# A two-layer hybrid decoder step on eight cores: the first weight casts tied to mixer stages, and the output projection moved between two turns

**Trace summary.** One profiled execution on the slowest core, in us unless ns is written; L12 is line 12 of the kernel. 1 busy time (PEld: TensorE's weight loads), 2 busy tenths in 40 slices (PEclk: granted clock), 3 DMA queues, 4 the chain that ended last, 5 costly groups with the idle time before them and its releaser, 6 DMA issues.

```text
span 1899.8 us, 28179 instructions; the slowest of 8 cores (1882.7 to 1899.8 us)
## 1 busy us (share of the span) xinstructions
PE 1646.8 (87%) x9238; PEld 814.6 (43%) x9238; DVE 854.5 (45%) x1796; ACT 712.2 (37%) x1314; POOL 154.3 (8%) x172
## 2 busy tenths in 40 slices
PE   4577952986989999999979997997999999999996
PEld 2233420543444444554434543443444444454442
DVE  3334510465246535564354635257253654434624
ACT  3134320431453226343444325431363435334432
POOL 1012100000011101011010101001010000000001
PEclk9788985998999999999989998998999999999998
DMA  9999997333187986997477977432355423533542
GB/s 189 213 138 197 196 166 89 97 104 96 50 265 159 195 159 180 208 228 135 133 226 164 216 150 218 161 117 81 116 152 193 151 92 129 209 126 111 189 155 90
DMA packets 103564, 296.51 MB, mean 156 GB/s; under 512 B 16960, under 2 KB 67040, under 8 KB 79328
## 3 DMA queue, kind: packets, MB, share of 16 engines
q1 hardware_dynamic: 49056, 238.72, 38.1%
q0 software_dynamic: 53664, 55.64, 25.1%
q10 hardware_dynamic: 704, 0.35, 0.1%
HBM read 325.46 MB, written 68.62 MB: 207 GB/s over the span
## 4 chain that ended last, share of the span: by engine, by line
PE 69%; DVE 8%; issue 7%; DMA 7%; ACT 4%; another core or an unknown queue 4%; POOL 1%; DVEq 0%; ACTq 0%; POOLq 0%; SPq 0%
PE pst L777 44%; PE pst L1027 22%; DMA s_fr<-w_in 2%; DMA s_row<-x 2%; DVE s_acc L1274 2%; DMA s_mr<-wc 1%; PE pst L1008 1%; PE pst L817 1%; ACT s_sring L1234 1%; DMA nap<-scr 0%; DVE s_hbuf L1562 0%; DMA s_row<-xp 0%; DVEq L435 0%; PE pst L826 0%
## 5 line engine op out<-in xcount | busy, mean ns | idle before, releaser
L777 PE MATMUL pst<-s_xbF,s_fr 128*128 128x512 bf16 (+1 forms) x2560 | 519.1, 357 | 8.4 <-ACT s_sring L1234 7.4
L1027 PE MATMUL pst<-s_fr,s_hbuf 128*128 128x512 bf16 x2176 | 503.5, 382 | 1.2 <-ACT s_hbuf L1237 1.0
L777 PEld LDWEIGHTS pst<-s_xbF,s_fr 128*128 128x128 bf16 x2560 | 232.5, 100 | 257.6 <-issue 38.0
L1234 ACT ACTIVATE s_sring<-pst 128x512 f32<-128x512 f32 x320 | 168.3, 530 | 419.1 <-PE pst L777 350.1
L1027 PEld LDWEIGHTS pst<-s_fr,s_hbuf 128*128 128x128 bf16 x2176 | 210.9, 98 | 243.8 <-issue 12.3
L777 PE MATMUL pst<-s_xbM,s_mr 128*128 128x512 bf16 (+3 forms) x1280 | 257.4, 351 | 19.1 <-DMA s_mr<-wc 7.8
L1569 DVE SCALAR_TENSOR_TENSOR s_acc<-s_acc,pst 128x512 f32<-128x512 f32 x204 | 139.2, 686 | 173.7 <-PE pst L1027 173.4
L777 PEld LDWEIGHTS pst<-s_xbM,s_mr 128*128 128x128 bf16 (+1 forms) x1280 | 114.5, 98 | 145.8 <-issue 34.9
L1562 DVE TENSOR_TENSOR s_hbuf<-s_sring 128x512 bf16<-128x512 f32 x120 | 73.4, 611 | 218.9 <-ACT s_sring L1234 218.9
L777 PE MATMUL pst<-s_mr,s_ymix 128*128 128x512 bf16 x544 | 127.3, 382 | 7.4 <-ACT s_ymix L1203 5.4
L817 PE MATMUL pst<-s_cmask,s_row 128*128 128x128 bf16 x272 | 25.5, 253 | 118.7 <-DMA s_row<-xp 64.4
(11 more groups left out here) (163 smaller groups left out, 1259.4 us busy)
## 6 DMA issues: line engine op xcount, KB each, us to landing
s_fr<-wc SPq DMA_DIRECT2D x128, 1024.0 KB, 7.2
s_mr<-wc SPq DMA_DIRECT2D x44, 1024.0 KB, 10.2
wc<-w_ff POOLq DMA_DIRECT2D x32, 1024.0 KB, 40.7
x<-s_acc SPq DMA_DIRECT2D x17, 512.0 KB, 8.6
s_acc<-x SPq DMA_DIRECT2D x17, 512.0 KB, 7.7
s_acc<-xp SPq DMA_DIRECT2D x16, 512.0 KB, 10.8
yp<-s_acc SPq DMA_DIRECT2D x16, 512.0 KB, 3.0
s_mr<-wc SPq DMA_DIRECT2D x7, 1056.0 KB, 10.6
```

What stands on the lines that cost most here:

```text
L777: ins = pe.e.matmul(out, lhsT, rhs, start=start and i == 0, stop=stop and i == len(pieces) - 1, **kw)
L1027: ins = pe.e.matmul(b.c(0, 512), hidden(k, q, hc, c * 128, 128), w.c(hc * 512, 512), start=hc == 0, stop=hc == 7)
L1234: act.e.activation(r.c(0, tn), bank("up", k, q, hc, t).c(0, tn), AF.Relu).then_inc(*free("up", k, q, hc, t))
```

**Starting point.**

| what | value |
|---|---|
| time, median | 1901.08 us |
| the profiled execution | 1901.34 us |
| its span (slowest core) | 1899.8 us |
| spans of the eight cores | 1882.7 to 1899.8 us |
| TensorE matmul busy | 1646.8 us (87%) |
| VectorE, ScalarE, GpSimd busy | 854.5, 712.2, 154.3 us |
| software DMA queue (GpSimd's) | 55.64 MB, 25.1% of 16 engines' span |
| hardware DMA queue q1 | 238.72 MB, 38.1% |

**Task.**

```python
def decoder_layer(x, hist_a, s0, hist_c, p):
    ...
    mix, new_a, new_s, new_c, v_rows = token_mixers(x, hist_a, s0, hist_c, w_in, ..., w_out)
    x = layer_norm(ALPHA * x + mix, ln1_g, ln1_b)
    h = jnp.square(jax.nn.relu(x @ w_ff1)) @ w_ff2
    x = layer_norm(ALPHA * x + h, ln2_g, ln2_b)
    return x, new_a, new_s, new_c, v_rows

def token_mixers(x, ...):
    z = x @ w_in                      # 1024 -> 2576 columns
    ...                               # A: short gated conv, B: gated linear attention,
    ...                               # C: conv31 + LayerNorm, D: gMLP gating with tril(d_ws)
    y = jnp.concatenate([y_a, y_b, y_c, y_d], axis=-1) @ w_out
    return y, new_a, new_s, new_c, vv
```

**Change tried.** Four things move; no stage of the computation is added or dropped. The first eight casts of `wy` are queued at the start, and each of the other ten waits on GpSimd until TensorE has finished a named stage (`CAST_AFTER`, from the first output projection to the last gMLP stage of block 1). The gating weights `dw` of layer 0 are queued behind the first two tiles of `w_in` in place of behind all five, and `dw2`, which masks them on VectorE, comes later in the mixer. The whole output projection of block `k+1` stands between the second and the third turn of block `k+2`, and the ring `mr` carries its two tiles ahead of all tiles of those mixers. In a block with sample tokens, two `v` stages come ahead of the last turn.

```diff
--- before.py
+++ after.py
@@ -71,7 +71,7 @@
 MRING = [("m", 0, 0), ("m", 0, 1), ("f", 0, 0), ("f", 0, 1)] + [("m", 1, ti) for ti in MORDER]
 for _k in range(2, NBLK + 1):
     _m = [("m", _k, ti) for ti in MORDER] if _k < NBLK else []
-    MRING += _m[:1] + [("f", _k - 1, 0), ("f", _k - 1, 1)] + _m[1:]
+    MRING += [("f", _k - 1, 0), ("f", _k - 1, 1)] + _m
 PLACE = {t: ("fr", i) for i, t in enumerate(FRING)}
 PLACE.update({t: ("mr", i) for i, t in enumerate(MRING)})
 DEPTH_OF = {"fr": 3, "mr": 2}
@@ -173,18 +173,20 @@
             out += ([("pause", k)] if c == 0 else []) + [("turn", k, c)] + ([("xr", k, c + 2)] if c + 2 < n else [])
     if k % NSB == 0:
         out += [("mcon", k), ("dw", k)] if k else []
-    out += [("lr", k), ("v", k, 0), ("gate", k), ("v", k, 1)]
     if s:
-        out += [("v", k, 2)]
+        i = out.index(("turn", k, 4))
+        out[i:] = [("v", k, 0), ("v", k, 1)] + out[i:] + [("lr", k), ("v", k, 2), ("gate", k)]
+    else:
+        out += [("lr", k), ("v", k, 0), ("gate", k), ("v", k, 1)]
     out += [("g", k, 0), ("scan", k), ("g", k, 1), ("ah", k, 0), ("ah", k, 1), ("q", k), ("k", k)] + ([("ahist", k)] if s else [])
     out += [("ac", k, 0), ("kmask", k), ("ac", k, 1), ("ktr", k), ("ab", k, 0), ("ab", k, 1), ("sc", k, 0), ("ds", k, 0), ("aconv", k, 0), ("aconv", k, 1)]
     if s or is_last(k):
         out += [("aout", k)]
-    out += [("sc", k, 1), ("ds", k, 1), ("dv", k, 0), ("go", k, 0)] + ([("dw2", k)] if k % NSB == 0 else [])
+    out += [("sc", k, 1), ("ds", k, 1), ("dv", k, 0), ("go", k, 0)]
     out += [("sc", k, 2), ("ds", k, 2), ("dv", k, 1), ("go", k, 1), ("gn", k, 0), ("sc", k, 3), ("ds", k, 3)]
     if s:
         out += [("s0", k), ("dv", k, 2)]
-    out += [("dn1", k), ("du", k, 0), ("du", k, 1), ("gnb", k, 0), ("go", k, 2), ("dn2", k), ("gt", k, 0), ("go", k, 3), ("gn", k, 1)]
+    out += [("dn1", k), ("du", k, 0), ("du", k, 1), ("gnb", k, 0), ("go", k, 2), ("dn2", k), ("gt", k, 0), ("go", k, 3), ("gn", k, 1)] + ([("dw2", k)] if k % NSB == 0 else [])
     if is_last(k):
         out += [("gout", k)]
     if s:
@@ -284,7 +286,7 @@
         ms = []
         if k + 2 < NBLK:
             ms = mixer_stages(k + 2)
-            i = ms.index(("ah", k + 2, 0))
+            i = ms.index(("turn", k + 2, 2))
             ms = ms[:i] + op_stages(k + 1) + ms[i:]
         elif k + 1 < NBLK:
             ms = [("pause", k), ("pause", k)] + op_stages(k + 1)
@@ -294,6 +296,13 @@
     return out
 
 
+
+
+FIRST_CASTS = [0, 1] + ff_tiles(0)
+CAST_AFTER = [("op", 0, 0, 0), ("op", 0, 3, 1), ("v", 1, 1), ("g", 1, 1), ("q", 1), ("ac", 1, 1), ("ab", 1, 1), ("sc", 1, 1), ("dv", 1, 1), ("du", 1, 1)]
+EXTRA = {"op": (), "v": (), "sc": (), "dv": (), "g": (0,), "q": (0,), "ac": (0,), "ab": (0,), "du": (0,)}
+
+
 def with_followers(stages):
 
     todo, out, now = [], [], 0.0
@@ -304,7 +313,6 @@
     for c in range(4):
         later(0.0, "al", 0, c)
     later(0.0, "mcon", 0)
-    later(0.0, "dw", 0)
     for i, t in enumerate([("m", 0, 0), ("m", 0, 1)] + FRING[:3]):
         later(0.0, "ws", 0, t)
         for c in range(4, NACC):
@@ -312,8 +320,8 @@
                 later(0.0, "al", *CHUNKS[c])
     later(40.0, "ln", 0, 0)
     later(90.0, "ln", 0, 1)
-    for i, j in enumerate([0, 1] + ff_tiles(0)):
-        later(8.0 * i if i < 2 else 16.0 + 11.0 * (i - 2), "wy", 0, j)
+    for j in FIRST_CASTS[:8]:
+        later(0.0, "wy", 0, j)
     for s in stages:
         while todo and min(todo)[0] <= now:
             x = min(todo)
@@ -349,6 +357,8 @@
                 later(11.0, "al", *CHUNKS[a])
             if c == nchunks(k) - 1 and k == NSB - 1:
                 later(9.0, "ln", k + 1, 1)
+        if s in CAST_AFTER:
+            later(0.0, "wy", 0, FIRST_CASTS[8 + CAST_AFTER.index(s)])
         if s == ("up", k, 3, 7) and k + 1 < NBLK:
             later(0.0, "nc", k + 1, 0)
             later(0.1, "nc", k + 1, 1)
@@ -376,7 +386,7 @@
         for t in first.get(s, ()):
             use[t] = now
         now += us_of(s)
-    out, todo, now = [("wl", t[1], t) for t in [("m", 0, 0), ("m", 0, 1)] + FRING[:3]], [], 0.0
+    out, todo, now = [("wl", 0, ("m", 0, 0)), ("wl", 0, ("m", 0, 1)), ("dw", 0)] + [("wl", 0, t) for t in FRING[:3]], [], 0.0
     for s in stages:
         while todo and min(todo)[0] <= now:
             todo.sort()
@@ -1594,6 +1604,9 @@
                     pool.e.dma_start(out=xin(k, c).c(0, 1024), in_=src).then_inc(*up16("xrow%d" % (i % 2), k, c))
                 elif stage == "wy":
                     j, = a
+                    if FIRST_CASTS.index(j) >= 8:
+                        after = CAST_AFTER[FIRST_CASTS.index(j) - 8]
+                        pool.wait_ge(*got(*after, *EXTRA[after[0]]))
                     pool.e.dma_start(out=DAP(wc_d, (5 + j) * 128 * WCOLS, [[WCOLS, 128], [512, 8], [1, 512]]), in_=wsrc(0, ("f", 0, j))
                                      ).then_inc(*up16("wx%d" % (5 + j), 0))
                 elif stage == "wx":
```

**Effect.** About level: a run takes 0.31% less time than it did.

The changed kernel takes 1892.6 us against 1899.72 us before (medians of seven runs each; the 1901.08 us of the table before is one of those runs). The ratio is 0.9969, with a 95% interval of 0.9957 to 0.9982; it is taken over fast runs alone, without the one run before that took 2099.38 us. That is 6 to 7 us faster, where 36 us were forecast.

What follows compares the result with a forecast made beforehand. With TensorE busy 87% of the span, only its waits, mainly for rows of x, could be won. The terms 12 - 15 - 8 - 5 - 30 + 10 = -36 us gave about 1865 us, range 1835 to 1900.

Steps and rivals of the forecast that it cites:

- The later blocks: Blocks after the third: the moved projection's 15 us cover row waits of at most 10.5 us each, removing about 30 of 38 us.
- 10 us of new waits: Charge for w_in tiles that now follow the projection in their ring, where a tile takes 10.2 us to land.
- The third block's wait: TensorE's 57.3 us wait for a row at the third turn: row about 12 us later, output projection running inside the wait.
- 28 us of work: Third block: 15 us of projection matmuls, about 8 us of feed-forward work, and 5 us for the sample row's wait.
- the wait of the sample row: A 5 us wait that was to go behind other work too.
- The 12 us: Third block's awaited row: landing about 12 us later because all eighteen casts, not seventeen, lie ahead of it.
- The gating weights: Earlier loading removes most of the 17.2 us wait at 65 to 82 us, but the longer row wait swallows this.
- The rival: Six blocks wait full tile landings, 60 us; casts end 15 us later; 58 us gained: about 1918 us; slower: chance 0.06.

**Why the prediction was half right, and the expected gain did not come.**

The cause of the measured 7 us (ratio 0.9969): the output projection fills part of the third block's long wait for rows of x, and nothing else in the change was seen to bring time. With the projection at its old place in all blocks the kernel took 1.0058 of the time before, 0.9% more than the changed kernel; with it moved in the third block alone it took 0.9972. The projection was always moved together with its ring order and the two `v` stages. With the casts queued as before its worth is less sure: 0.9972 with it moved against 0.9994 with the gating weights moved alone, and these intervals overlap. The gain is small for two reasons: the filled wait ended later, and in all later blocks the move exchanged one wait for another.

**The later blocks: the step that failed.** I expected about 30 of 38 us of row waits to go there, and charged 10 us of new waits, for tiles of `w_in` that follow the projection in their ring. The rows did what was forecast: from the transposes of the second block to the end, as the mean of the cores, row waits fell from 36.2 to 2.6 us. The 10 us were the mistake, in size and in kind. New waits of 32.2 us came: 16.9 us for VectorE's copy of the last turn, 10.9 us for the projection's own second tile, 4.4 us for sums on VectorE that free PSUM. Waits for a `w_in` tile, the ones I had charged, came to 0.1 us. With the projection back at its old place in blocks 3 to 7 the row waits returned, the new waits went, and the time was the same (0.9972).

How the new waits come about shows in block 3 after the change. First the timeline of TensorE, then that of VectorE (start, us, instruction, idle before):

```profile
569.07 0.61 PE L827 MATMUL pst<-s_cmask,s_row 128*128 128x128 bf16 x8
569.51 3.62 PE L1037 MATMUL pst<-s_fr,s_hbuf 128*128 128x512 bf16 x16
577.36 3.57 PE L787 MATMUL pst<-s_xbM,s_mr 128*16 128x512 bf16 x8 [4.23 <-DVE s_xbM L1317]
```

```profile
570.29 0.68 DVE L1557 SCALAR_TENSOR_TENSOR s_acc<-s_acc,pst 128x512 f32<-128x512 f32 x1
...
572.38 1.28 DVE L1284 SCALAR_TENSOR_TENSOR s_acc<-s_acc,s_fst,s_lng 128x1024 f32<-128x1024 f32 x1
573.84 1.28 DVE L1287 SCALAR_TENSOR_TENSOR s_acc<-s_acc,s_fst,s_lng 128x1024 f32<-128x1024 f32 x1 [0.18 <-DVE s_acc L1284]
...
576.53 0.68 DVE L1317 COPY s_xbM<-pst 128x1024 bf16<-128x1024 bf16 x1
```

The turn's transposes were issued by 569.7 us, but VectorE's instructions stand in the order of the stages, and the projection that was put ahead of that turn brought its sums and norms (L1557, L1284, L1287) ahead of the copy as well. TensorE then stood 4.23 us, much the same in four of the five blocks. The chain of waits of the same block shows the tile (start, us, what):

```profile
529.13 9.41 DMA x<-s_acc
538.61 0.33 SPq L1656
539.03 8.77 DMA s_mr<-wc
547.94 2.48 PE pst L787 x8
```

The load of the projection's tile stands on SyncE's queue behind the refill of an accumulator (L1656), and that waits for the store of the block before, which took 9.41 us. When the projection came later in the order, neither of the two waits was there.

**The third block's wait: right in kind, a little off in size.** I set 28 us of work against a row that would land 12 us later. As the mean of the cores the third row landed at 334.9 us where it had landed at 318.1, so 16.8 us later; and from this landing to the block's conv the kernel needs 125.4 us where it needed 151.8, so 26.4 us of work went into the wait. Of the 28 us, 5 stood for the wait of the sample row, which no row shown has: it was 2.1 us on the slowest core before.

The 12 us I had given to the one more cast that is queued ahead of the row. By itself it costs that: with gating weights and casts moved and the projection at its old place, the row landed at 331.5 us, against 319.1 with the gating weights moved alone, and the kernel took 1.0058 of the time before against 0.9994. What I had left out is that the moved projection delays the row too. With the casts queued as before and the projection moved the row landed at 334.6 us, and the kernel took 0.9972 of the time before, as good as with the waits of the casts (0.9969). The two delays do not add up; why not stays open, and a second execution of the same start, the kernel with the projection moved in the third block alone, had the row at 339.8 us, so 5 us between kernels say little.

In all six kernels with these rows, on every core, the third row landed 1.2 us after the last cast queued ahead of it, however early it was issued (after the change on core 6: issued at 273.7 us, cast landed at 336.4, row at 337.6). So what slows the casts delays the row. With the moved projection SyncE's queue had carried 3.14 MB more by 340 us (core 6, against the kernel with only the gating weights moved), three tiles that the new ring order and the work inside the wait ask for; and in the first 240 us, with the DMA engines full, the cast queue had carried 0.93 MB less. So what fills the wait also lengthens it. That these loads are the reason is argued from the bytes, and was not tried apart.

**The gating weights: right.** They won 11.6 us by the second block's gate, and I expected the longer row wait to swallow them. Moved alone they won 8.6 us there, kept none of it past the third block's turns, and the kernel took 0.9994 (0.9964 to 1.0025) of the time before.

**The rival.** The strongest case for a slower kernel was six full tile landings of 60 us. Such waits came, at 10.9 us in all, for another tile. Its other part, casts that end later, did cost time where nothing filled the wait: 1.0058 of the time before with the projection back, against 0.9994 with the gating weights alone.

**The sum.** Predicted: 12 - 28 - 30 + 10 = -36 us. Measured: 16.8 - 26.4 - 33.6 + 32.2 = -11.0 us, where the last matmul ended 8.5 us earlier as the mean of the cores and the timed median fell by 7. Of what is missing, the new waits are 22 us: they were charged at 10 and came to 32.2. The row was 5 us later than counted, and the row waits gave 4 us more.

What bounds the start was shown by leaving the third block's rows out: on the four cores that ran at an undisturbed clock the end came 57.5 us earlier than in the changed kernel, with no new wait for a feed-forward tile. The casts themselves were in time; a small row behind them was not.

**What to carry to other kernels.**

When work is moved to fill a wait, move in thought all that it drags along: the loads that it asks for, and the sums and norms that its results put on another engine ahead of what the waiting engine needs next. A wait whose end is set by a full queue takes back what is won ahead of it, so count only the work that moves from behind its end to before it. And a small transfer that gates an engine should not share a queue with large ones that are not needed for long.

**What was not expected of the hardware.**

With the DMA engines full (share 1.03 on core 6 in the first 240 us of both kernels), what one queue moved earlier came out of the other, in time and not byte for byte. With the projection moved SyncE's queue carried 28.86 MB against 26.30 and took 40.1% of the engines against 37.4; GpSimd's carried 16.63 MB against 17.56 and took 61.5% against 64.8. A megabyte of GpSimd's queue, mostly casts, so took 2.6 times as much of the engines' time as one of SyncE's (64.8% for 17.56 MB, 37.4% for 26.30). A row of 0.25 MB that was issued at 273.7 us, 70 us after the last cast ahead of it, landed at 337.6 us, 1.2 us after that cast. From the second block's transposes to the end, matmuls in the changed kernel took 3.2 us more beside the waits (1359.1 us less 72.0 idle, against 1357.4 less 73.5); no run explains that.
